# Gate and up products of a mixture of experts as three float32r products, with the weights laid out by partition and the rows turned one expert ahead

## The chip, the cores and the metric

One core of a Trainium2 chip runs the whole program. The metric is device microseconds of one execution; the times given are the median of three runs. The profile is of one execution, and its engines are named PE (TensorE), PEld (TensorE's weight loads), DVE (VectorE), ACT (ScalarE), POOL (GpSimd) and SP (SyncE). DMAs are issued by SP (queue q1) and, where rows are picked by an index, by POOL (queue q0).

## What is computed

One layer of a streaming encoder for 1024 prompt rows and 64 sample rows of 1024 values, all in float32: two groups of attention heads, an output projection, a layer norm, a mixture of 32 experts, and a second layer norm. Only the experts are touched. Each row h is given to two of the 32 experts, with a weight for each:

```python
hid = silu(einsum('td,edf->tef', t, w_g)) * einsum('td,edf->tef', t, w_u)   # d 1024, f 256, e 32
y   = einsum('tef,efd->td', hid * gate[..., None], w_d)
out = layer_norm(ALPHA * h + y)
```

The kernel computes for each expert only the rows that chose it, 2 x 1088 in all.

## The kernel before, in words

The kernel runs four stages one behind the other. Each engine has its own program, in the order in which it is written, and the engines meet only at semaphores (`wait_ge`, `then_inc`).

Stage 1 projects the rows, stage 2 computes the attention, stage 3 multiplies by the output weights, normalizes, and chooses experts. Stage 3 writes for each expert a list of 128 entries (row to read, row to write, weight); unused entries point out of bounds and move nothing. The products of stages 1 and 3 are already made of split operands: an operand is rounded to float32r (the high part), the rest is subtracted (the low part), and high x high, high x low and low x high are summed in PSUM (L629, L830).

Stage 4 goes through the 32 experts, eight to a loop body, and is what the change touches. For expert e:

- SP loads the list (`load_list`, L558) and the weights (`load_expert`, L410 to L414): gate and up, each 1 MB, into the two halves of `wgu`, and down, 1 MB, into `wdn`. Gate and up arrive in pieces of 256 values, down in pieces of 1024. There are four slots; a slot is loaded again when the down product of its last expert is done (`dn_made`).
- POOL gathers the expert's rows into `hg` (L1716), one of two buffers.
- PE turns the rows with eight transposes into PSUM banks 2 and 3 (`rows_turned`, L892). ACT copies one bank to `hgT`, DVE the other.
- PE multiplies `hgT` by `wgu` in eight float32 matmuls of 512 columns (`gate_up`, L902; the trace has two records for each).
- ACT takes silu of the gate half (L1184), DVE multiplies it by the up half into `hid` (L1567).
- PE turns `hid` (`hidden_turned`), DVE copies it to `hidT` (L1573), and PE multiplies by `wdn` in four float32 matmuls of 512 columns (`down`, L920).
- ACT and DVE each copy one half of the product, times the row's weight, into `y` (L958, L1579); POOL scatters it to `pair_d` (L1724).

The order on PE in iteration e is: turn the rows of e, down product of e - 2, turn the hidden rows of e - 1, gate and up of e. On POOL the order is gather of e, scatter of e - 3, and so on. Behind the stage the two rows of each token are loaded, added on PE, and normalized with `g2b` and `b2b`, which SP loads at the start of stage 4.

Of the kernel before, what the change touches and what calls it, by code (L numbers as in the profile page):

```python
# [55 lines left out]
SLOTS = 4  # L56
TABS = 8
# [82 lines left out]
def build(nc, a, out):  # L140
    with ExitStack() as ctx:  # L141
# [25 lines left out]
        ring_base = top[0]  # L167
        for s in range(2):
            wgu[s] = place(top, f"wgu{s}", [P, KD, 2 * FE])
            wdn[s] = place(top, f"wdn{s}", [P, FE // P, D])  # L170
# [93 lines left out]
        m4 = [region]  # L264
        hgT = [place(m4, f"hgT{p}", [P, KD, P]) for p in range(2)]
# [4 lines left out]
        g2b, b2b = place(m4, "g2b", [P, D]), place(m4, "b2b", [P, D])  # L270
# [3 lines left out]
        m6 = list(m5)  # L274
        w_o = place(m5, "w_o_sb", [P, KD, D])

        wgu[3] = place(m6, "wgu3", [P, KD, 2 * FE])
        wdn[3] = place(m6, "wdn3", [P, FE // P, D])
        hg = [place(m6, f"hg{p}", [P, D]) for p in range(2)]
        assert m6[0] <= m5[0]  # L280
# [3 lines left out]

        hi_base = (nc.sbuf_usable_end - KD * D * 4) // 64 * 64
        hi, hi1, hi2 = [hi_base], [hi_base], [hi_base]
        w_raw = place(hi1, "w_raw", [P, KD, D])
        w_ol = place(hi, "w_ol", [P, KD, D])
        wgu[2] = place(hi2, "wgu2", [P, KD, 2 * FE])
        wdn[2] = place(hi2, "wdn2", [P, FE // P, D])  # L290

# [5 lines left out]
        assert m5[0] <= hi_base  # L297
# [8 lines left out]
        names = """const_in lam_in lam_prod lam_exp lam_done x_made rope_in wuq_in wukv_in  # L306
# [7 lines left out]
            pre_made rows_done cnt_made swp_done before0  # L314
            hg_zero hgT_made hgT_copied gu_made silu_done hid_done hidT_made hidT_copied dn_made
            y_lo y_hi add_done fstat frstd fmul fin_done f_out sum_made sum_read fnorm ln2_in""".split()
        S = {n: sem(n) for n in names}
        x_in_s = [sem(f"x_in_s{p}") for p in range(2)]
        win_s = [sem(f"win_s{c}") for c in range(len(ZC))]
# [7 lines left out]
        w_s = [sem(f"w_s{s}") for s in range(SLOTS)]  # L327
# [3 lines left out]
        f_in = [sem(f"f_in{p}") for p in range(NF)]  # L331
# [20 lines left out]
        def _(sp):  # L352
# [54 lines left out]

            def load_expert(s, e):

                sp.dma_start(wgu[s][:, :, 0:FE], a["w_exp_gate"][0, bass.ds(e, 1)].rearrange(  # L410
                    "a (k p) f -> p (a k) f", p=P)).then_inc(w_s[s], 16)
                sp.dma_start(wgu[s][:, :, FE:2 * FE], a["w_exp_up"][0, bass.ds(e, 1)].rearrange(
                    "a (k p) f -> p (a k) f", p=P)).then_inc(w_s[s], 16)
                sp.dma_start(wdn[s][:], a["w_exp_down"][0, bass.ds(e, 1)].rearrange(  # L414
                    "a (k p) f -> p (a k) f", p=P)).then_inc(w_s[s], 16)

# [1399 lines left out]
```

## Time and profile before

| | |
|---|---|
| median of 3 runs | 1299.49 us (1294.39, 1299.49, 1302.13) |
| the profiled execution | span 1295.3 us from its first to its last instruction; the profile tells no other time of it, and what lies around the span is at most the 6.8 us to the slowest of the runs |
| PE busy | 1170.6 us, 90% of the span |
| PEld busy | 793.8 us, 61% |
| DVE busy | 549.1 us, 42% |
| ACT busy | 346.3 us, 27% |
| POOL busy | 199.5 us, 15% |
| moved by DMA | 204.02 MB in 174089 packets |
| costliest group | L902, gate and up, 512 matmul records, 226.9 us |
| stage 4 | about 857 to 1230 us; the last 65 us of the span are the second layer norm |

How to read it: a busy share over the whole span is a mean of four stages with different limits. A matmul's duration in the trace holds time in which the next one already runs, so the distance between two starts is what one costs. "PEclk" is the granted clock of TensorE as a share of 2.4 GHz, and "DMA" the mean busy share of the core's 16 DMA engines.

### The profile page before, as it was taken

Reading aid. Unit: us, or ns where it says so; the run is one execution under the profiler, and the core shown is the slowest. Engines: PE = TensorE matmul, PEld = TensorE weight load, DVE = VectorE, ACT = ScalarE, POOL = GpSimd, SP = SyncE. Lnnn points to the kernel's source line nnn. Section 1 sums busy time; section 2 is a strip of 40 time slices with the busy share of each in tenths; the row PEclk is TensorE's granted clock in tenths of the full one; section 3 lists DMA queues with packets and bytes.
Section 4 is the critical chain, followed back from the end, with each engine's and each line's share of the span. In section 5 each row is a group of like instructions: output and inputs, shape, how many; then the busy total and the mean of one; then the engine's idle time right before and its main releaser. Section 6 shows DMA issues by size and latency. Waiting matters only on the chain. (4 is left out here: it accounts for less than half of the span.)

```text
span 1295.3 us, 16601 instructions
## 1 busy us (share of the span) xinstructions
PE 1170.6 (90%) x5385; PEld 793.8 (61%) x5385; DVE 549.1 (42%) x1494; ACT 346.3 (27%) x787; POOL 199.5 (15%) x210
## 2 busy tenths in 40 slices
PE   5799999999599999999969999459999999999881
PEld 4588888888287878666648887334444444444330
DVE  2422222222256565788856787712211112221166
ACT  2312222222145454555542221101111111111111
POOL 0100000000061000000012432211111111111147
PEclk9799999999899999999979988679999999999986
DMA  8612222222791313111021111357999998889082
GB/s 274 204 39 87 87 87 86 86 79 70 183 339 41 79 39 100 61 60 61 1 71 50 66 65 52 111 181 272 340 353 339 322 331 304 307 312 320 25 316 98
DMA packets 174089, 204.02 MB, mean 158 GB/s; under 512 B 46032, under 2 KB 143760, under 8 KB 174032
## 3 DMA queue, kind: packets, MB, share of 16 engines
q1 hardware_dynamic: 164240, 185.42, 44.5%
q0 software_dynamic: 9792, 17.88, 3.7%
q8 instruction: 31, 0.51, 0.2%
q14 instruction: 26, 0.21, 0.1%
HBM read 171.75 MB, written 47.23 MB: 169 GB/s over the span
## 5 line engine op out<-in xcount | busy, mean ns | idle before, releaser
L902 PE MATMUL ps<-wgu,hgT 128*128 128x512 f32 x512 | 226.9, 596 | 1.5 <-DVE hgT L1561 1.5
L745 PE MATMUL ps<-hk,hq 64*128 64x512 f32 (+9 forms) x416 | 156.1, 502 | 8.5 <-DMA hv<-v_d 4.0
L902 PEld LDWEIGHTS ps<-wgu,hgT 128*128 128x128 f32 x512 | 95.4, 191 | 110.3 <-issue 110.3
L629 PE MATMUL ps<-w_in_sb,xT 128*128 128x512 f32 (+2 forms) x360 | 134.2, 373 | 9.5 <-DVE w_in_rest L1290 9.5
L629 PE MATMUL ps<-w_in_sb,xTl 128*128 128x512 f32 (+2 forms) x360 | 128.8, 358 | 0.0
L776 PEld LDWEIGHTS ps<-hv,pT 128*128 128x128 f32 (+2 forms) x936 | 115.3, 190 | 21.1 <-issue 8.8
L629 PE MATMUL ps<-w_in_rest,xT 128*128 128x512 f32 (+2 forms) x360 | 127.8, 355 | 0.0
L1083 ACT ACTIVATE pr<-ps,nmax 128x1024 f32<-128x1024 f32 (+5 forms) x144 | 102.7, 713 | 84.1 <-DVE nmax L1360 69.2
L776 PE MATMUL ps<-hv,pT 128*128 128x64 f32 (+5 forms) x936 | 121.3, 274 | 0.0
L920 PE MATMUL ps<-wdn,hidT 128*128 128x512 f32 x256 | 115.3, 593 | 1.1 <-DVE hidT L1573 1.1
L1360 DVE TENSOR_REDUCE nmax<-ps 128x1 f32<-128x1024 f32 (+5 forms) x144 | 104.3, 726 | 8.6 <-PE ps L745 4.2
L1567 DVE TENSOR_TENSOR hid<-sil,ps 128x256 f32<-128x256 f32 x32 | 13.5, 421 | 206.0 <-ACT sil L1184 206.0
L745 PEld LDWEIGHTS ps<-hk,hq 96*128 96x128 f32 (+3 forms) x416 | 63.8, 184 | 58.0 <-issue 38.6
L629 PEld LDWEIGHTS ps<-w_in_sb,xT 128*128 128x128 f32 x360 | 69.0, 192 | 20.9 <-DVE w_in_rest L1290 10.1
L629 PEld LDWEIGHTS ps<-w_in_rest,xT 128*128 128x128 f32 x360 | 69.2, 192 | 11.7 <-issue 2.2
L920 PEld LDWEIGHTS ps<-wdn,hidT 128*128 128x128 f32 x256 | 46.2, 190 | 47.7 <-issue 46.4
L629 PEld LDWEIGHTS ps<-w_in_sb,xTl 128*128 128x128 f32 x360 | 68.9, 191 | 9.5
L599 PE MATMUL ps<-const,pr 128*128 128x128 f32 (+2 forms) x468 | 71.0, 278 | 2.9 <-DVE pr L1375 2.9
L958 ACT ACTIVATE pT<-ps 128x512 f32<-128x512 f32 (+2 forms) x120 | 53.8, 459 | 72.0 <-PE ps L599 71.9
L1724 POOL DMA_INDIRECT pair_d<-y,tab x32 | 32.3, 1009 | 252.8 <-DVE y L1579 244.2
L1184 ACT ACTIVATE sil<-ps 128x256 f32<-128x256 f32 x32 | 12.3, 384 | 205.9 <-PE ps L902 205.9
L599 PEld LDWEIGHTS ps<-const,pr 128*128 128x128 f32 (+2 forms) x468 | 52.9, 147 | 20.1 <-issue 9.1
(178 smaller groups left out, 1534.1 us busy)
## 6 DMA issues: line engine op xcount, KB each, us to landing
wgu<-in_w_exp_gate SPq DMA_DIRECT2D x32, 1024.0 KB, 7.3
wgu<-in_w_exp_up SPq DMA_DIRECT2D x32, 1024.0 KB, 10.6
wdn<-in_w_exp_down SPq DMA_DIRECT2D x32, 1024.0 KB, 13.6
yy<-pair_d SPq DMA_DIRECT2D x8, 1024.0 KB, 12.5
w_in_raw<-in_w_in SPq DMA_DIRECT2D x3, 2048.0 KB, 10.2
x_in<-in_x_prompt SPq DMA_DIRECT2D x8, 512.0 KB, 3.2
w_raw<-in_w_out SPq DMA_DIRECT2D x1, 4096.0 KB, 14.9
xr<-in_x_prompt SPq DMA_DIRECT2D x8, 512.0 KB, 3.3
```

The lines of the kernel that those rows point to most:

```text
L599: return pe.transpose(ps[0:n, bank, col:col + R], src, const[0:R, C_ID:C_ID + R])
L629: mm = pe.matmul(ps[:, bank, 0:n], x[p][:, k, :].bitcast(F32R), w[:, k, c0:c0 + n].bitcast(F32R), start=k == 0 and i == 0, stop=k == KD - ...
L745: mm = pe.matmul(ps[0:R, 2 * pair + c0 // 512, 0:c1 - c0], hq[a.hp][m * DD:m * DD + width, a.i * P:a.i * P + R], hk[a.hp][m * DD:m * DD + ...
L776: mm = pe.matmul(ps[0:a.rows, 6 + a.p, 0:V], pT[a.p][0:w, b, 0:a.rows], hv[a.hp][0:w, vb, 0:V], start=b == 0, stop=b == a.blocks - 1)
L902: mm = pe.matmul(ps[:, p, :], hgT[p][:, k, :], wgu[w][:, k, :], start=k == 0, stop=k == KD - 1)
L920: mm = pe.matmul(ps[:, 5 + half, :], hidT[p][:, k, :], wdn[s % SLOTS][:, k, 512 * half:512 * (half + 1)], start=k == 0, stop=k == 1)
L958: return nc.scalar.activation(dst, src, ACT.Copy, scale=1.0 if scale is None else scale)
L1083: nc.scalar.activation(pr[a.p][m][0:a.rows, 0:a.keys], sc, ACT.Exp, bias=nmax[pair][0:a.rows, :], accum_out=psums[a.p6][m][0:a.rows, :]).t ...
L1184: nc.scalar.activation(sil[p][:], ps[:, p, 0:FE], ACT.Silu).then_inc(S["silu_done"], 1)
L1360: v.tensor_reduce(nmax[pair][0:a.rows, :], sc[:, 0:a.keys], AX.X, ALU.max, negate=True).then_inc(S["max_done"], 1)
L1567: v.tensor_tensor(hid[p][:], sil[p][:], ps[:, p, FE:2 * FE], ALU.mult).then_inc(S["hid_done"], 1)
L1724: g.indirect_dma_start(pair_d, bass.IndirectOffsetOnAxis(ap=tab[s][:, 1:2], axis=0), y[p][:], None, bounds_check=2 * TOK - 1, oob_is_err=F ...
```

## The change

Gate and up become three float32r products. ACT rounds the loaded `wgu` in four parts into `whi`, which has two buffers; DVE writes the rest, `wgu` less `whi`, over `wgu` itself, under the name `wlo`. ACT copies the turned rows, rounded, into `hgT` (both halves), and DVE the rest into `hgTl`. ACT also takes over the copy of `hidT`. PE waits for each of the four parts of the weights.

The host lays the weights out by partition: `w_gu` holds 16 KB in a row for each partition, gate and up together, and `w_dn` 8 KB. An expert is two loads instead of three. The slots of gate/up and of down are refilled separately, each behind its own wait.

The order on PE in iteration e becomes: turn the rows of e, turn the hidden rows of e - 2, gate and up of e - 1, down product of e - 2. `g2b` and `b2b` now share memory with a buffer of `whi`, and are loaded when the last gate and up product is done. Buffers move in SBUF, and the semaphores of two groups of loads are shared.

The diff, without the placement of buffers and the names of semaphores:

```diff
+            def load_gu(s, e):
+                sp.dma_start(wgu[s][:].rearrange("p k f -> p (k f)"),
+                             a["w_gu"][bass.ds(e, 1)].rearrange("a p f -> p (a f)")).then_inc(gu_s[s], 16)
+            def load_dn(s, e):
+                sp.dma_start(wdn[s][:].rearrange("p k f -> p (k f)"),
+                             a["w_dn"][bass.ds(e, 1)].rearrange("a p f -> p (a f)")).then_inc(dn_s[s], 16)
             def load_expert(s, e):
...
+                load_gu(s, e)
+                load_dn(s, e)
...
-            sp.wait_ge(S["cnt_made"], 1)
-            for dst, name in ((g2b, "ln2_g"), (b2b, "ln2_b")):
-                sp.wait_ge(S["rows_done"], NT + 1)
-                sp.dma_start(dst[:], a[name][0].partition_broadcast(P)).then_inc(S["ln2_in"], 16)
...
+            def refill(e, s, of):
+                sp.wait_ge(S["gu_made"], e - SLOTS + 1)
+                load_gu(s % SLOTS, of)
+                sp.wait_ge(S["dn_made"], e - SLOTS + 1)
+                load_dn(s % SLOTS, of)
             for s in range(SLOTS, TABS):
-                sp.wait_ge(S["dn_made"], s - SLOTS + 1)
-                load_expert(s % SLOTS, s)
+                refill(s, s, s)
             with sp.Fori(1, n * GROUPS) as g:
                 for s in range(TABS):
                     e = g * TABS + s
                     sp.wait_ge(y_s[s % 2], (e - TABS) // 2 * 16 + 16)
                     load_list(s, g)
-                    sp.wait_ge(S["dn_made"], e - SLOTS + 1)
-                    load_expert(s % SLOTS, (g % GROUPS) * TABS + s)
+                    refill(e, s, (g % GROUPS) * TABS + s)
+            sp.wait_ge(S["gu_made"], n * NE)
+            for dst, name in ((g2b, "ln2_g"), (b2b, "ln2_b")):
+                sp.dma_start(dst[:], a[name][0].partition_broadcast(P)).then_inc(S["ln2_in"], 16)
...
             def rows_turned(e, s):
                 p = s % 2
                 pe.wait_ge(hg_s[p], (e // 2 + 1) * 16)
                 need(pe, S["hgT_copied"], 2 * e)
+                need(pe, S["hgTl_made"], e)
...
-            def gate_up(e, s, g):
+            def gate_up(e, s):
                 p, w = s % 2, s % SLOTS
-                pe.wait_ge(w_s[w], (g * (TABS // SLOTS) + s // SLOTS + 1) * 48)
-                pe.wait_ge(S["hgT_copied"], 2 * e + 2)
+                pe.wait_ge(S["hgTl_made"], e + 1)
                 need(pe, S["hid_done"], e - 1)
-                for k in range(KD):
-                    mm = pe.matmul(ps[:, p, :], hgT[p][:, k, :], wgu[w][:, k, :], start=k == 0, stop=k == KD - 1)
+                for c in range(GU_PARTS):
+                    pe.wait_ge(S["wlo_made"], GU_PARTS * e + c + 1)
+                    for k in range(c * KD // GU_PARTS, (c + 1) * KD // GU_PARTS):
+                        for n, (x, wt) in enumerate(((hgT, whi[p]), (hgTl, whi[p]), (hgT, wlo[w]))):
+                            mm = pe.matmul(ps[:, p, :], x[p][:, k, :].bitcast(F32R), wt[:, k, :].bitcast(F32R),
+                                           start=k == 0 and n == 0, stop=k == KD - 1 and n == 2)
                 mm.then_inc(S["gu_made"], 1)
...
                     rows_turned(e, s)
                     if not first or s >= 2:
-                        down(e - 2, (s - 2) % TABS)
+                        hidden_turned(e - 2, (s - 2) % TABS)
                     if not first or s >= 1:
-                        hidden_turned(e - 1, (s - 1) % TABS)
-                    gate_up(e, s, g)
+                        gate_up(e - 1, (s - 1) % TABS)
+                    if not first or s >= 2:
+                        down(e - 2, (s - 2) % TABS, g if s >= 2 else g - 1)
...
+            def round_gu(e, s, trip, parts):                         # ACT
+                p, w = s % 2, s % SLOTS
+                if 0 in parts:
+                    act.wait_ge(gu_s[w], (trip * (TABS // SLOTS) + s // SLOTS + 1) * 16)
+                    need(act, S["gu_made"], e - 1)
+                for c in parts:
+                    k = slice(c * KD // GU_PARTS, (c + 1) * KD // GU_PARTS)
+                    copy(whi[p][:, k, :].bitcast(F32R), wgu[w][:, k, :]).then_inc(S["whi_made"], 1)
...
                     rows_copy(e, s)                                  # ACT, body of the loop
                     if not first or s >= 2:
+                        hidT_copy(e - 2, (s - 2) % TABS)
+                    if not (first and s == 0):
+                        round_gu(e, s, g, (0, 1))
+                    if not first or s >= 1:
+                        silu(e - 1, (s - 1) % TABS)
+                    if not (first and s == 0):
+                        round_gu(e, s, g, (2, 3))
+                    if not first or s >= 2:
                         y_copy(e - 2, (s - 2) % TABS)
-                    silu(e, s)
...
-                    rows_copy(e, s)                                  # DVE, body of the loop
+                    rest_of_rows(e, s)
+                    if not (first and s == 0):
+                        rest_of_gu(e, s, (0, 1))
+                    if not first or s >= 1:
+                        hidden(e - 1, (s - 1) % TABS)
+                    if not (first and s == 0):
+                        rest_of_gu(e, s, (2, 3))
                     if not first or s >= 2:
                         y_copy(e - 2, (s - 2) % TABS)
-                    if not first or s >= 1:
-                        hidT_copy(e - 1, (s - 1) % TABS)
-                    hidden(e, s)
```

Here `rest_of_rows` and `rest_of_gu` are DVE's subtractions, of 128x1024 for the rows and of four parts of 128x1024 for the weights. The comments that name an engine are added.

## Rows read from the trace of the kernel before

**Rows 1.** Stretches of stage 4: length, busy time (count), PEclk, DMA share, GB/s

```profile
950.00:1050.00 100.00, 100.00 (x300) 48.87 (x299) 18.65 (x34) 14.33 (x26) 17.95 (x18) 1.00 0.97 337
1050.00:1200.00 150.00, 150.00 (x450) 73.12 (x448) 29.59 (x54) 22.38 (x40) 26.35 (x26) 1.00 0.90 309
```

**Rows 2.** Timeline, one expert: start us, length us, engine, line, operation [idle before]

```profile
954.80 1.04 PE L599 MATMUL ps<-const,hg 128*128 128x128 f32 x8
...
955.00 0.38 ACT L1184 ACTIVATE sil<-ps 128x256 f32<-128x256 f32 x1 [6.27 <-PE ps L902]
...
955.67 3.60 PE L920 MATMUL ps<-wdn,hidT 128*128 128x512 f32 x8
...
959.11 0.38 PE L599 MATMUL ps<-const,hid 128*128 128x128 f32 x2
...
959.32 7.03 PE L902 MATMUL ps<-wgu,hgT 128*128 128x512 f32 x16
...
959.45 0.75 DVE L1579 TENSOR_SCALAR y<-ps,tab 128x512 f32<-128x512 f32 x1 [2.70 <-PE ps L920]
...
961.07 1.02 POOL L1724 DMA_INDIRECT pair_d<-y,tab  x1 [6.92 <-DVE y L1579]
...
964.54 1.01 POOL L1716 DMA_INDIRECT hg<-h_d,tab  x1 [2.45 <-DMA tab<-list_d]
...
966.19 1.04 PE L599 MATMUL ps<-const,hg 128*128 128x128 f32 x8
```

**Rows 3.** Tile hg, from 855 us: from the gather's issue to its landing

```profile
DMA to landing us min/median/max: 4.2/7.8/9.0
```

**Rows 4.** Timeline of PE, stage 3, the output projection

```profile
773.10 0.39 PE L830 MATMUL ps<-w_o_sb,mTl 128*128 128x512 f32 x1
...
774.70 0.39 PE L830 MATMUL ps<-w_o_sb,mT 128*128 128x512 f32 x1
```

**Rows 5.** Stretches around changes of the clock, stages 3 and 4

```profile
746.70:751.10 4.40, 4.16 (x37) 3.90 (x36) 2.78 (x5) 2.13 (x3) 1.90 (x4) 1.00 0.36 119
751.50:754.90 3.40, 3.40 (x10) 2.64 (x9) 3.33 (x6) 0.00 (x0) 1.54 (x1) 0.50 0.00 0
...
1220.70:1221.90 1.20, 0.09 (x2) 0.06 (x1) 1.08 (x2) 0.67 (x1) 0.00 (x0) 1.00 0.00 0
...
857.00:868.00 11.00, 10.13 (x26) 4.75 (x26) 1.28 (x4) 1.43 (x3) 1.18 (x2) 0.83 0.95 353
```

**Rows 6.** Chain that ended last: start us, us, what

```profile
1229.97 5.39 DMA yy<-pair_d
```

**Rows 7.** Groups by form, 50 to 130 us: count | busy us, mean ns

```profile
L958 ACT ACTIVATE xT<-ps 128x1024 fp32r<-128x1024 f32 x3 | 3.1, 1032 | 1.4 <-PE ps L599 1.4
...
L1296 DVE TENSOR_TENSOR xTl<-ps,xT 128x1024 fp32r<-128x1024 f32 x3 | 3.7, 1221 | 11.2 <-ACT xT L958 11.2
```

**Rows 8.** Timeline of POOL, early in stage 4

```profile
881.16 1.02 POOL L1724 DMA_INDIRECT pair_d<-y,tab  x1 [12.37 <-DVE y L1579]
882.48 1.02 POOL L1716 DMA_INDIRECT hg<-h_d,tab  x1 [0.31 <-issue]
```

**Rows 9.** Stretches in which only loads run: 4 KB and 1 KB pieces

```profile
1234.00:1244.00 10.00, 8.60 (x15) 3.75 (x16) 2.66 (x4) 0.00 (x0) 0.00 (x0) 0.72 1.03 416
882.50:885.00 2.50, 2.50 (x7) 1.14 (x6) 0.00 (x0) 0.00 (x0) 1.00 (x1) 1.00 1.00 340
```

**Rows 10.** DMA queues, 863 to 1228 us: packets, MB, share of 16 engines

```profile
q0 software_dynamic: 8725, 16.73, 12.1%
```

**Rows 11.** Timeline of SP, one batch of loads

```profile
1153.18 0.37 SPq L410 DMA_DIRECT2D wgu<-in_w_exp_gate  x1
...
1154.27 1.16 SPq L414 DMA_DIRECT2D wdn<-in_w_exp_down  x1
```

**Rows 12.** DMA issues of 1153 to 1155 us: count, median us to landing

```profile
wdn<-in_w_exp_down SPq DMA_DIRECT2D x1, 1024.0 KB, 13.4
```

**Rows 13.** DMA issues of the whole execution

```profile
hk<-dkT_d SPq DMA_DIRECT2D x4, 640.0 KB, 4.7
```

More of the change, by code:

```diff
@@ L56 @@
 SLOTS = 4
+GU_PARTS = 4
 TABS = 8
@@ L264, in build @@
         m4 = [region]
+        hg = [place(m4, f"hg{p}", [P, D]) for p in range(2)]
         hgT = [place(m4, f"hgT{p}", [P, KD, P]) for p in range(2)]
@@ L296, in build @@
         frs = [place(m5, f"frs{t}", [P, 1]) for t in range(NF)]
-        assert m5[0] <= hi_base
+        m6 = [m5[0]]
+        w_o = place(m5, "w_o_sb", [P, KD, D])
+        hi_base = m5[0]
+        w_raw = place([hi_base], "w_raw", [P, KD, D])
+        w_ol = place([hi_base], "w_ol", [P, KD, D])
+        whi[0] = place(m6, "whi0", [P, KD, 2 * FE])
+        for s in range(2, SLOTS):
+            wlo[s] = place(list(m6), f"wlo{s}", [P, KD, 2 * FE])
+            wgu[s] = place(m6, f"wgu{s}", [P, KD, 2 * FE])
+            wdn[s] = place(m6, f"wdn{s}", [P, FE // P, D])
         m7, m8 = [ring_base], [hi_base]
@@ L326, in build @@
         ent_s = [sem(f"ent_s{p}") for p in range(2)]
-        w_s = [sem(f"w_s{s}") for s in range(SLOTS)]
+        gu_s = [sem(f"gu_s{s}") for s in range(SLOTS)]
+        dn_s = [sem(f"dn_s{s}") for s in range(SLOTS)]
         tab_s = [sem(f"tab_s{s}") for s in range(TABS)]
@@ L330, in build, with f_value @@
         y_s = [sem(f"y_s{p}") for p in range(2)]
-        f_in = [sem(f"f_in{p}") for p in range(NF)]
+        load_s = [sem(f"load_s{p}") for p in range(NF)]
+        win_s, f_in = load_s[:len(ZC)], load_s
+        def f_value(t):
+            return 32 if t < len(ZC) else 16
         late_s = sem("late_s")
@@ L919, in down @@
                     for k in range(2):
-                        mm = pe.matmul(ps[:, 5 + half, :], hidT[p][:, k, :], wdn[s % SLOTS][:, k, 512 * half:512 * (half + 1)],
+                        mm = pe.matmul(ps[:, 5 + half, :], hidT[p][:, k, :], wdn[w][:, k, 512 * half:512 * (half + 1)],
                                        start=k == 0, stop=k == 1)
@@ L1175, in rows_copy, with hidT_copy @@
                 p = s % 2
-                act.wait_ge(S["hgT_made"], 2 * e + 1)
                 need(act, S["gu_made"], e - 1)
-                copy(hgT[p][:, 0:4, :], ps[:, 2, :].rearrange("p (k r) -> p k r", r=P)).then_inc(S["hgT_copied"], 1)
+                for half in range(2):
+                    act.wait_ge(S["hgT_made"], 2 * e + 1 + half)
+                    copy(hgT[p][:, 4 * half:4 * half + 4, :].bitcast(F32R),
+                         ps[:, 2 + half, :].rearrange("p (k r) -> p k r", r=P)).then_inc(S["hgT_copied"], 1)
+            def round_gu(e, s, trip, parts):
+                p, w = s % 2, s % SLOTS
+                if 0 in parts:
[4 more added lines that the diff above has]
+                    copy(whi[p][:, k, :].bitcast(F32R), wgu[w][:, k, :]).then_inc(S["whi_made"], 1)
+            def hidT_copy(e, s):
+                p = s % 2
+                act.wait_ge(S["hidT_made"], e + 1)
+                need(act, S["dn_made"], e - 1)
+                copy(hidT[p][:].rearrange("p k r -> p (k r)"), ps[:, 4, 0:2 * P]).then_inc(S["hidT_copied"], 1)
             def silu(e, s):
@@ L1595, in _ @@
             ins.then_inc(S["hg_zero"], 1)
+            rest_of_gu(0, 0, range(GU_PARTS))
+            ve_.wait_ge(S["swp_done"], 1)
+            n = ve_.value_load(more[0:1, 0:1], min_val=0, max_val=SWEEPS - 1) + 1
             body4(0, True)
@@ L1786, in rope_table, with expert_layout, rows @@
     return np.concatenate(cols, 1).astype(np.float32)
+def expert_layout(gate, up, down):
+    def rows(w):
+        w = np.asarray(w)[0]
+        return w.reshape(NE, w.shape[1] // P, P, w.shape[2]).transpose(0, 2, 1, 3)
+    gu = np.concatenate([rows(gate), rows(up)], axis=3)
+    return {"w_gu": gu.reshape(NE, P, KD * 2 * FE), "w_dn": rows(down).reshape(NE, P, FE // P * D)}
 _OUTS = [("y_prompt", (1, SEQ, D)), ("y_sample", (1, DEC, D)),
```

83 lines of the change are left out of this document (39 added, 44 removed).

## The prediction

> **What bounds the kernel now.** I read the table of stretches first: from 950 to 1200 us TensorE is busy in every microsecond at the full clock, and the DMA engines 0.97 and later 0.90 of the time [rows 1]. The change touches nothing else, so the question is what ends a period of that stage, the experts. In the timeline of one expert [rows 2] the reader is to see TensorE's four blocks back to back: eight transposes of the gathered rows (954.80 to 955.67, 0.87 us), the down product of two experts back (to 959.11, 3.44), two transposes of the hidden rows (0.21), and 16 matmul records of gate and up (959.32 to 966.19, 6.87). They sum to 11.39 us, the whole period; 32 of them are about 365 us. TensorE bounds the stage, and the DMA engines are close behind.
>
> Second, what has slack: the gather of the row list. It starts at 964.54 [rows 2], lands 7.8 us later in the median (4.2 to 9.0) [rows 3], so at 972.3, and TensorE turns those rows one period after 966.19, at 977.6. Some 5 us are spare.
>
> **TensorE's part.** A gate and up product of eight float32 matmuls (two records each) becomes 24 float32r ones. The same form, three products of split operands with 512 columns, stands in the output projection: seven starts from 773.10 to 774.70 are 0.229 us apart [rows 4]. 24 x 0.229 = 5.49 against 6.87: 1.38 us less in each expert, 44 us in 32. The iteration is then 0.87 + 0.21 + 5.49 + 3.44 = 10.0 us. Both ends: the rate depends on the clock alone, so 0.229 is the low end and twice that the high one (for the time that the clock rival gives).
>
> At the start, gate and up of expert 0 now stand behind the turning of expert 1's rows; the clock there is 0.83 in the mean of 857 to 868 us [rows 5]. I take 2 us lost (0 to 4). At the end, the last down product stands behind the same copies as before. The ln2 rows, 1 MB, are loaded during the last down products instead of at the start: nothing either way, since the copies and scatters behind them last longer than the 5.4 us that a load of 1 MB took [rows 6]. So without a stall: 44 - 2 = 42 us.
>
> **ScalarE and VectorE.** Each expert adds four ScalarE copies of 128x1024 (about 1.03 each) and four VectorE subtractions (1.22) [rows 7], and one more VectorE subtraction for the rows. With what they do already that is about 7 us on each, inside 10: no bound by themselves. Gate and up of an expert are only multiplied in the next iteration, over 5 us behind the last subtraction. But the order on each queue has a price. Silu starts 0.20 us after the gate and up product ends and takes 0.38 [rows 2]; then ScalarE makes parts 2 and 3 (to 1.66 and 2.72 after that end), VectorE subtracts them (to 2.95 and 4.18), and only behind these stands VectorE's copy of y, 0.75 us [rows 2]. It ends 4.98 after gate and up, so 1.54 us after the down product that it reads.
>
> **The wait that I expect to take over.** The down product moves from the front of an iteration to its end. Its y copies, the scatter behind them and, on the same GpSimd queue, the next gather move with it. Scatter starts 0.87 us after the y copy (960.20 to 961.07) [rows 2], the gather 1.32 after the scatter (881.16 to 882.48, where no list is awaited) [rows 8]. So the gather of expert e+1 starts 1.54 + 0.87 + 1.32 = 3.73 us after the down product that closes iteration e-1, and TensorE wants those rows when iteration e is over, 10.0 us after the same point. It must land within 6.3 us. The median now is 7.8 [rows 3].
>
> SyncE makes it worse. Its queue holds gate/up, then down, of each expert, each behind its own wait. Down's slot comes free at the end of an iteration, and everything queued behind that wait (the next list and the next 2 MB of gate and up) leaves at the same moment: 3 MB go out in one batch, 2 to 4 us ahead of scatter and gather. How long does the batch last? A load that finds the queues empty (1 MB, 1229.97) takes 5.39 us, and a running one moves 416 GB/s [rows 6, 9]; 1.05 MB are 2.5 us, so 2.9 are the start. 3.15 MB at 416 are 7.6. A scatter and a gather move 16.73 MB / 64 each [rows 10], 0.52 MB together, 1.3 us. With 0.3 to the issue the queues are empty 0.3 + 2.9 + 7.6 + 1.3 = 12.1 us after the down product. The same sum for a batch of before (1153.18 issued, 2 MB in 1 KB packets at 340 GB/s [rows 9], 1 MB at 416) gives 2.9 + 6.2 + 2.5 + 1.3, so 1166.1; its last load landed at 1154.27 + 13.4 = 1167.7 [rows 11, 12]. The last engine is 1.6 us later than the mean one: up to 13.7.
>
> So G, from the down product to rows landed, is 3.73 + 4.2 = 7.9 with free queues, 11.5 at the median landing, 12.1 to 13.7 if the rows land last of the batch. The new weight packets are larger than any load of the stage has; the nearest, 640 KB in rows of 5 KB, landed in 4.7 [rows 13], that is 1.8 us behind the start or 360 GB/s, so they may also be slower (weights 8.7 instead of 7.6). I take a landing of 8.7, between median and maximum and nearer to the maximum since a whole batch is ahead: G = 12.4.
>
> A gather is issued two iterations ahead of its use, so two periods last 10.0 + G: P = (10.0 + 12.4) / 2 = 11.2, a stall of 1.2 us a period (or 2.4 in every second one). It binds from expert 4 to 30, 27 times; the first have no batch and the last no loads. 27 x 1.2 = 32 us of the 42 are given back. What is left: -10 us.
>
> **The sum.** The profiled execution has a span of 1295.3 us, and the median of the three runs is 4.2 above it. 1295.3 - 10 = 1285.5, and with the same 4.2: **1290 us**. With a landing at the median, 7.8, P is 10.8 and the time 1279; with G = 13.0 P is 11.5 and the time 1298. That is the forecast's own range.
>
> **Rivals.**
> *No stall, 1258 us.* If the engines serve the rows ahead of the large weight packets, a gather lands in 6.3 us or less and all 42 us stay. For it: 4.2 us with free queues. Against it: the median of 7.8, with queues as full. The Trainium skill (DMA: Bandwidth & Descriptors, Queues, rings and completion order) says that each engine goes round its queues and drains a whole packet of several descriptors from one before it switches; by that a gather could be through in one turn, and this rival would be the result. No row here parts one engine from another.
>
> *The slowest engine sets the landing, 1298 to 1310.* The lists fill about the first 68 of 128 partitions (2176 entries over 32 experts). If an engine serves fixed partitions, some carry twice the mean of rows, and G is 13.4 to 13.7, P about 11.8: 27 x 1.8 = 48 us of stall against the 42, 1306. For it: the 1.6 us above [rows 11, 12]. The Trainium skill (DMA: Bandwidth & Descriptors, The descriptor swizzle) gives a fixed set of eight partitions to each engine, partitions 0 to 63 to one half of the engines; the spread of 1.6 us agrees. Against it: the gathers of before landed in 9.0 us at most [rows 3], and here they would need 9.7 to 10.
>
> *The clock falls, slower: 1312.* Where TensorE does 4.4 us of transposes and narrow products (746.7 to 751.1) the granted clock is 0.50 for the 3.4 us behind it; after 1.1 us idle at 1220.7 it stays at 1.00 [rows 5]. If stalls come as 2.4 us in every second iteration, with 1.08 us of transposes behind them that is 3.5, between the two. Each fall makes 3.4 us run at half speed, 1.7 lost; 13 of them 22 us. It decides from a stall of about 2.5 us on, and makes -10 into +12.
>
> **Chances.** Forecast 0.45, no stall 0.13, slowest engine 0.22, clock 0.18, others 0.02. A measurement of this kernel can't tell 0.5% (6.5 us) from no change. The forecast lies two thirds on the faster side, one third within; the slowest engine half within, half slower; the clock slower but for a little. Faster 0.30 + 0.13 + 0.01 = 0.44, same 0.15 + 0.11 + 0.01 = 0.27, slower 0.29. The range leaves out most of the no-stall case and the end of the clock's: 1262 to 1317. The forecast's own is 1279 to 1298.
>
> **What would show it.** Gate and up records 0.23 us apart show TensorE's step. The wait for the gathered rows ahead of the transposes of L599 in most iterations, one to two and a half microseconds each, shows the stall; none shows the first rival. The gather's start about 3.7 us after the down product's end, and its landing near 8.7, show the two halves of G; the weights landing together with it, that they compete. A clock of 0.50 inside the stage shows the third rival. I am wrong if TensorE waits for the weights' low parts instead (ScalarE or VectorE late), or if the stage's period is not half of 10.0 plus G.

## The result and the profile after

The kernel after took 1317.28 us in the median of 20 runs (1301.62 to 1330.13), the kernel before 1299.57 in the median of 20: 18 us more. The ratio is 1.0086, interval 1.0061 to 1.0111: slower by 0.9%, 11 us (the ratios here leave out runs in a slower state, six of the 20 of after, which the medians hold, so this one is smaller than that of the two medians). The forecast was 1290, in a range of 1262 to 1317. The median lies 0.3 us beyond the end of that range, and on the wrong side of before.

The two answers of the table of stretches that stand against [rows 1]: length, busy time of PE, PEld, DVE, ACT and POOL (count), PEclk, DMA share, GB/s.

```profile
950.00:1050.00 100.00, 87.59 (x355) 60.71 (x354) 59.56 (x59) 52.10 (x76) 19.25 (x17) 0.98 0.86 316
1050.00:1200.00 150.00, 130.90 (x514) 91.01 (x513) 84.90 (x86) 75.67 (x111) 29.30 (x24) 0.95 0.80 293
```

TensorE, busy in every microsecond before, is now idle for 12 to 13% of the stage, at a clock that is not always full, and the DMA engines are less busy than before, not more. Nothing is busy all the time any more: that is the sign of a chain of waits. The groups of the page name it (the last column is the idle time ahead of the group and what ended it):

```profile
L1623 DVE TENSOR_TENSOR wlo<-wgu,whi 128x1024 fp32r<-128x1024 f32 x128 | 150.9, 1221 | 15.9 <-ACT whi L981 15.9
L981 ACT ACTIVATE whi<-wgu 128x1024 fp32r<-128x1024 f32 x128 | 128.3, 1059 | 0.0
L614 PE MATMUL ps<-const,hg 128*128 128x128 f32 x256 | 40.0, 307 | 60.3 <-DMA hg<-h_d,tab 60.3
```

The rounding and the subtractions cost what was reckoned (1.06 and 1.22 us each), and no gate and up product waits for them (the groups of L920 show no idle time). The turning of the gathered rows waits 60.3 us for the gather. One expert in the timeline, the counterpart of [rows 2]:

```profile
955.18 3.60 PE L940 MATMUL ps<-wdn,hidT 128*128 128x512 f32 x8
...
958.94 0.33 SPq L422 DMA_DIRECT2D wdn<-in_w_dn  x1
959.10 0.74 DVE L1636 TENSOR_SCALAR y<-ps,tab 128x512 f32<-128x512 f32 x1
959.67 0.33 SPq L569 DMA_DIRECT2D tab<-list_d  x1
960.19 0.33 SPq L417 DMA_DIRECT2D wgu<-in_w_gu  x1
...
960.61 1.07 PE L614 MATMUL ps<-const,hg 128*128 128x128 f32 x8 [1.83 <-DMA hg<-h_d,tab]
960.72 1.02 POOL L1785 DMA_INDIRECT pair_d<-y,tab  x1 [9.51 <-DVE y L1636]
...
962.04 1.02 POOL L1777 DMA_INDIRECT hg<-h_d,tab  x1 [0.31 <-issue]
...
962.20 0.39 PE L920 MATMUL ps<-wlo,hgT 128*128 128x512 f32 x1
...
962.43 0.40 PE L920 MATMUL ps<-whi,hgT 128*128 128x512 f32 x1
...
972.76 1.06 PE L614 MATMUL ps<-const,hg 128*128 128x128 f32 x8 [1.83 <-DMA hg<-h_d,tab]
```

The down product ends at 958.78. SyncE then issues 3 MB within 1.7 us, the y copy ends 1.06 us behind it, the scatter leaves at 960.72, the gather at 962.04, 3.26 us behind the down product. TensorE does its work from 960.61 to 970.92, 10.3 us with the modelled end of the last product (from start to start an iteration without a wait is 10.04, below), and waits 1.83 us for that gather, until 972.76. The products' starts are 0.23 us apart. From tile hg, against [rows 3]:

```profile
DMA to landing us min/median/max: 3.8/10.1/11.2
```

Of the span of this profile (1320.9 us, 25.6 above before's), 20 us at half speed stand in the attention, around 354 us, which the change doesn't touch. A second profile of the same kernel, below, has only 3.4 us there: they belong to that execution. So stages are compared by the second profile too: from the first turning of rows to the end of the last down product it is 371.1 us before, 389.5 and 393.4 in the two profiles of after.

**Taking the clock out.** The rows show two levels, 1.00 and 0.50, so the mean granted clock c of a run tells how long it ran at half speed: 2 x (1 - c) x span. Its span less half of that time is nearly the same for all runs of a kernel: 1234 us for after with a standard deviation of 1.7, while its times differ by 28. For 37 runs of before (the first two groups below) it is 1226.1, with a deviation of 1.3. So +8 us are the kernel's own, and the rest is the clock: 162 us at half speed in the median of after, 145 in that of before, 8.5 us of time. The sum counts half of every microsecond at half speed as lost, also where TensorE waits in it, so it is an estimate. The stage by itself comes near it: in the two profiles of after it is 18.4 and 22.3 us longer than before, with 25 and 31 us more at half speed, so 6 and 7 us are its own. The table uses both. The period is the mean distance of two turnings of rows, experts 8 to 30; G the mean from the down product's end to the rows' turning.

| kernel | us, median | ratio to before (interval) | period | G | us at half speed | span less half of them |
|---|---|---|---|---|---|---|
| before | 1298.8 | | 11.4 | | 145 | 1226.1 |
| after | 1317.3 | 1.0086 (1.0061 to 1.0111) | 12.19 | 13.75 | 162 | 1234.2 |
| after_again | 1318.3 | | 12.44 | 14.12 | 166 | 1233.4 |
| layout_alone | 1294.6 | 0.9947 (0.9920 to 0.9974) | 11.4 | | 127 | 1227.9 |
| old_layout | 1285.3 | 0.9874 (0.9776 to 0.9973) | 10.81 | 11.47 | 145 | 1208.8 |
| pieces_4k | 1309.4 | 1.0039 (0.9995 to 1.0082) | 11.75 | 13.21 | 163 | 1226.0 |
| spread_rows | 1300.7 | 1.0046 (1.0017 to 1.0075) | 11.76 | 13.07 | 148 | 1223.4 |
| gu_ahead | 1295.2 | 0.9964 (0.9926 to 1.0002) | 10.91 | 11.60 | 167 | 1213.2 |
| filled_wait | 1305.9 | 1.0056 (1.0025 to 1.0086) | 11.92 | 13.67 | 129 | 1237.4 |
| gather_early | 1267.7 | 0.9717 (0.9657 to 0.9778) | 10.73 | | 135 | 1196.0 |
| early_lists | 1252.6 | 0.9685 (0.9592 to 0.9778) | 10.08 | | 129 | 1186.1 |
| early_lists_spread | 1251.5 | 0.9629 (0.9557 to 0.9702) | 10.08 | | 127 | 1185.5 |

(Kernels ran in three groups, each with its own runs of before, whose medians were 1299.98, 1295.30 and 1300.15; the ratios are to these, that of after to 20 runs with a median of 1299.57.)

### The profile page after: what moved, and what is told of

Same layout as the page of the kernel before. It is cut to its first block and busy times, and to the rows that moved or that the text cites. A ratio compares the mean times of both kernels' runs of the same rounds, so it can differ in the third digit from the quotient of the medians.

```text
span 1320.9 us, 17564 instructions
## 1 busy us (share of the span) xinstructions
PE 1149.5 (87%) x5641; PEld 854.4 (65%) x5641; DVE 703.5 (53%) x1590; ACT 491.7 (37%) x979; POOL 208.6 (16%) x210
## 5 line engine op out<-in xcount | busy, mean ns | idle before, releaser
L760 PE MATMUL ps<-hk,hq 64*128 64x512 f32 (+9 forms) x416 | 160.5, 513 | 8.0 <-ACT pr L1106 3.8
L1623 DVE TENSOR_TENSOR wlo<-wgu,whi 128x1024 fp32r<-128x1024 f32 x128 | 150.9, 1221 | 15.9 <-ACT whi L981 15.9
L981 ACT ACTIVATE whi<-wgu 128x1024 fp32r<-128x1024 f32 x128 | 128.3, 1059 | 0.0
L791 PE MATMUL ps<-hv,pT 128*128 128x64 f32 (+5 forms) x936 | 125.8, 280 | 0.0
L920 PE MATMUL ps<-whi,hgT 128*128 128x512 f32 x256 | 105.9, 413 | 0.0
L920 PE MATMUL ps<-whi,hgTl 128*128 128x512 f32 x256 | 102.7, 401 | 0.0
L920 PE MATMUL ps<-wlo,hgT 128*128 128x512 f32 x256 | 102.1, 399 | 0.0
L614 PE MATMUL ps<-const,hg 128*128 128x128 f32 x256 | 40.0, 307 | 60.3 <-DMA hg<-h_d,tab 60.3
L614 PEld LDWEIGHTS ps<-const,hg 128*128 128x128 f32 x256 | 32.9, 158 | 82.1 <-issue 55.4
L1614 DVE TENSOR_TENSOR hgTl<-ps,hgT 128x1024 fp32r<-128x1024 f32 x32 | 39.2, 1224 | 83.4 <-ACT hgT L981 83.4
L644 PEld LDWEIGHTS ps<-w_in_sb,xT 128*128 128x128 f32 x360 | 68.6, 191 | 20.5 <-DVE w_in_rest L1344 9.7
L1785 POOL DMA_INDIRECT pair_d<-y,tab x32 | 32.4, 1011 | 303.0 <-DVE y L1636 257.9
## 6 DMA issues: line engine op xcount, KB each, us to landing
wgu<-in_w_gu SPq DMA_DIRECT2D x32, 2048.0 KB, 10.7
w_in_raw<-in_w_in SPq DMA_DIRECT2D x3, 2048.0 KB, 10.2
```

Of the source, the lines that this page charges most:

```text
L614: return pe.transpose(ps[0:n, bank, col:col + R], src, const[0:R, C_ID:C_ID + R])
L644: mm = pe.matmul(ps[:, bank, 0:n], x[p][:, k, :].bitcast(F32R), w[:, k, c0:c0 + n].bitcast(F32R), start=k == 0 and i == 0, stop=k == KD - ...
L760: mm = pe.matmul(ps[0:R, 2 * pair + c0 // 512, 0:c1 - c0], hq[a.hp][m * DD:m * DD + width, a.i * P:a.i * P + R], hk[a.hp][m * DD:m * DD + ...
L791: mm = pe.matmul(ps[0:a.rows, 6 + a.p, 0:V], pT[a.p][0:w, b, 0:a.rows], hv[a.hp][0:w, vb, 0:V], start=b == 0, stop=b == a.blocks - 1)
L920: mm = pe.matmul(ps[:, p, :], x[p][:, k, :].bitcast(F32R), wt[:, k, :].bitcast(F32R), start=k == 0 and n == 0, stop=k == KD - 1 and n == 2)
L981: return nc.scalar.activation(dst, src, ACT.Copy, scale=1.0 if scale is None else scale)
```

## The experiments

**1. gather_early: is it the gather's place on GpSimd's queue?** The gather goes one place ahead.

```diff
                     gather(e, s, gr + 1)
-                    if not first or s >= 3:
-                        scatter(e - 3, (s - 3) % TABS)
+                    if not first or s >= 4:
+                        scatter(e - 4, (s - 4) % TABS)
```

> The kernel after, with GpSimd's order changed by one place: the gather of expert e stands ahead of the scatter of e - 4 instead of e - 3, so it no longer waits for the down product that ends two iterations before its use. Theory (the gather's place on the queue behind the y copy and the scatter sets the period): the gather starts at the beginning of an iteration, some 10 us sooner, the wait of TensorE for gathered rows goes from about 45 us in the steady part of the stage to under 5, the period falls from 12.1 to 10.2 us, and the time falls by some 25 x 1.9 = 48 us, from 1317 to 1262 to 1275, a ratio to before of 0.97 to 0.98. Rival (the period is set by something else, the DMA queues' throughput or ScalarE and VectorE): the period stays above 11.5 and the time above 1300. Rival on the clock: if the falls of the granted clock inside the stage come from the stalls, none is left inside it.

1267.65 us, ratio 0.9717: 48 us were expected, and 50 came in the medians, 48 by the two ratios. The wait and the period fell less than expected (11.0 us instead of under 5, 10.73 instead of 10.2). The gather no longer stands behind a down product, and most periods are 10.0 to 10.1. Eight of 31 are longer than 10.6, and one fall of the clock is left. What the gather waits for now is in tile hg, from 855 us:

```profile
  DMA tab<-list_d: 137.7, 21
...
  PE ps L614: 11.0, 9
...
DMA to landing us min/median/max: 4.2/9.1/13.4
```

138 us of waiting for lists, and 11.0 us, in nine waits, in which TensorE still waits for rows. The list leaves behind the down load on SyncE's queue.

**2. pieces_4k: is it the size of the weights' pieces?** The weights are laid out in pieces of 4 KB.

```diff
-                sp.dma_start(wgu[s][:].rearrange("p k f -> p (k f)"),
-                             a["w_gu"][bass.ds(e, 1)].rearrange("a p f -> p (a f)")).then_inc(gu_s[s], 16)
+                sp.dma_start(wgu[s][:].rearrange("p (c k) f -> p c (k f)", c=4),
+                             a["w_gu"][bass.ds(e, 1)].rearrange("a c p f -> p (a c) f")).then_inc(gu_s[s], 16)
...
-                sp.dma_start(wdn[s][:].rearrange("p k f -> p (k f)"), ...
+                sp.dma_start(wdn[s][:], a["w_dn"][bass.ds(e, 1)].rearrange("a k p f -> p (a k) f")).then_inc(dn_s[s], 16)
```

> The kernel after, with the weights laid out so that every piece of a load is 4 KB (gate and up in four pieces for a partition instead of one of 16 KB, down in two instead of one of 8 KB); the number of loads and all orders stay. Theory A (the rows take turns with pieces of weights, one for one, so 16 KB pieces let a 4 KB row through only every 0.6 to 0.7 us): the gather lands in about 7 to 8 us instead of 10.1, G falls from 14.0 to about 11, the period to 10.5, the time from 1317 to about 1275 to 1285. Theory B (the bytes that were issued ahead set the landing, whatever their pieces): the landing stays at 10 us or more, the period at 12, the time at 1310 to 1325.

The landing fell from 10.1 to 9.7 us, the period to 11.75, the time to 1309.4; with the clock taken out, 8 us. Theory A in the form written (one for one) wanted 7 to 8 us: missed. Theory B wanted no change: nearly so.

**3. old_layout: the other end of the piece sizes.** The kernel after, with the weights loaded as before: gate and up as two loads in pieces of 1 KB, down in pieces of 4 KB. The diff shows gate and up.

```diff
-                sp.dma_start(wgu[s][:].rearrange("p k f -> p (k f)"),
-                             a["w_gu"][bass.ds(e, 1)].rearrange("a p f -> p (a f)")).then_inc(gu_s[s], 16)
+                for n, name in enumerate(("w_exp_gate", "w_exp_up")):
+                    sp.dma_start(wgu[s][:, :, n * FE:(n + 1) * FE], a[name][0, bass.ds(e, 1)].rearrange(
+                        "a (k p) f -> p (a k) f", p=P)).then_inc(gu_s[s], 16)
```

> The kernel after with the weights laid out as before: gate and up as two loads in 1 KB pieces, down in 4 KB pieces; products and orders of after. Theory A (rows take turns with pieces one for one, so against 1 KB pieces a 4 KB row gets four fifths of an engine): the gather lands in about 8 us instead of 10.1, G is about 11.5, the period 10.8, the time 1275 to 1290, though the weights themselves land later. Theory B (bytes ahead): 1 KB pieces move at 340 instead of 416 GB/s, the landing is 10 us or more, the time 1310 to 1335.

1285.3 us, inside what theory A gave. Tile hg from 855 us, then two stretches:

```profile
  PE ps L615: 20.2, 15
...
DMA to landing us min/median/max: 4.5/7.8/9.4
```

```profile
950.00:1050.00 100.00, 95.03 (x396) 65.48 (x395) 65.54 (x66) 57.95 (x86) 21.80 (x19) 1.00 1.02 349
1050.00:1150.00 100.00, 92.66 (x384) 64.09 (x383) 64.34 (x65) 56.67 (x83) 24.61 (x20) 1.00 0.96 327
```

The landing is 7.8 us again, the median of before [rows 3], and the wait for rows falls from 60.3 to 20.2 us. So the change's layout by itself costs 32 us in the median, 27 by the two ratios (four runs of old_layout, so its interval is wide) and 25 with the clock taken out: by each count more than the change lost (18, 11 and 8).

**4. layout_alone: the same layout in the kernel before.** Gate and up as one load of 16 KB pieces, down as one of 8 KB pieces, all else as before.

```diff
-                sp.dma_start(wgu[s][:, :, 0:FE], a["w_exp_gate"][0, bass.ds(e, 1)].rearrange(
...
+                sp.dma_start(wgu[s][:].rearrange("p k f -> p (k f)"),
+                             a["w_gu"][bass.ds(e, 1)].rearrange("a p f -> p (a f)")).then_inc(w_s[s], 16)
```

> The kernel before, with only the layout of the expert weights changed: gate and up as one load of 16 KB pieces, down as one of 8 KB pieces, products and orders as before. Both theories: time within 0.5% of before, since the gather has 5 us to spare there. Theory A: the gather's median landing rises from 7.8 to 10 us or more. Theory B: it stays at 7 to 8, since the same bytes stand ahead.

Tile hg from 855 us:

```profile
DMA to landing us min/median/max: 4.1/10.2/12.1
```

From 7.8 to 10.2 by the layout alone, with the same bytes in the same order: theory A's direction, against B. Every period stays at 11.4 us, since the gather's 5 spare us cover it. The time is 0.5% lower, but with the clock taken out 2 us higher: the runs have less time at half speed (127 us against 145). In the two profiles the stage holds 6 us of it in either kernel, and where the runs save it is not shown.

What happens on the queues can be read from the DMA view of short stretches (packets, MB, share of 16 engines; q1 carries the weights, q0 the rows). Kernel after, 963 to 969 us, while gate and up come in:

```profile
q1 hardware_dynamic: 293, 2.12, 91.4%
q0 software_dynamic: 78, 0.28, 11.4%
```

Kernel after, 969 to 972 us, when they are in:

```profile
q0 software_dynamic: 208, 0.40, 34.2%
q1 hardware_dynamic: 17, 0.03, 3.0%
```

Kernel before, 965.5 to 967.5 us, rows beside pieces of 1 KB:

```profile
q1 hardware_dynamic: 378, 0.39, 55.5%
q0 software_dynamic: 134, 0.40, 50.2%
```

In the first of these stretches no row moves before 965.0 us, 4.3 us behind the scatter's issue; in before the first one moves 4.4 us behind it. So the share to compare is that of 965 to 969 us: beside 16 KB pieces the rows got 17% of the engines' time, the weights 81%. Beside the 4 KB pieces of pieces_4k (990.5 to 995.5 us) they got 36%, beside the 1 KB pieces of old_layout (1011 to 1015 us) 44%, and in before 50%. From the first row of a scatter to the last one of the gather behind it the rows took 6.5 us in after, 5.4 in pieces_4k and 3.9 in old_layout, in the median. With small pieces the rows overtake the weights; with large ones they come in behind them, in a tail in which most engines have nothing to do. Turns of one row for one piece would give the rows a fifth, a half and four fifths of an engine; the shares over all 16 engines are near that beside 16 KB and well under it beside 1 KB. How an engine shares its turns exactly stays open, and the 9.7 us of the 4 KB case fit neither theory as written. Nor is the size of the pieces parted from the number of loads in the old layout, where gate and up are two.

**5. spread_rows: do half of the engines set the landing?** Each list is loaded as two halves, to the even and to the odd partitions.

```diff
-                sp.dma_start(tab[s][:], list_d[bass.ds(sweep * P, P), bass.ds(e, 1), :].rearrange(
-                    "p a w -> p (a w)")).then_inc(tab_s[s], 16)
+                for half in range(2):
+                    sp.dma_start(tab[s][half::2, :], list_d[bass.ds(sweep * P + 64 * half, 64), bass.ds(e, 1), :].rearrange(
+                        "p a w -> p (a w)")).then_inc(tab_s[s], 16)
```

> The kernel after, with each list loaded by two DMAs so that its entries 0 to 63 go to the even partitions and 64 to 127 to the odd ones; a list's 68 or so rows then lie over all 128 partitions instead of the first 68. In the trace of after the 16 engines' landings of a gather fall into two groups of eight, 1.7 us apart. Theory S (the rows of a gather and of a scatter load only half of the engines, and these set the landing): the two groups close up, the landing falls by about 1.5 us, G from 13.8 to about 12.3, the period by 0.75, the time by 20 us to 1285 to 1298. Rival (the lag is of the queue, not of the engines that hold the rows): landing and time as after, 1305 to 1325.

The median landing went from 10.1 to 9.4 us, the period down by 0.43, the time with the clock taken out by 11 us: about half of what theory S gave. A plainer case is the pair early_lists and early_lists_spread (below), where the gather meets the 16 KB pieces from the start. Each of the 16 engines reports its own landing; of the gathers of experts 8 to 27, in us behind the issue, in the median:

| | 8th engine | 9th engine | last engine | landing in the trace, median |
|---|---|---|---|---|
| early_lists | 5.3 | 9.0 | 11.2 | 11.2 |
| early_lists_spread | 5.8 | 6.3 | 8.1 | 8.1 |

With the list in the first partitions the engines fall into eight early and eight late ones, nearly 4 us apart; with the rows spread the gap is gone and the landing 3 us shorter. For a transfer to all 128 partitions the Trainium skill says the same (DMA: Bandwidth & Descriptors, The descriptor swizzle): one half of the engines writes partitions 0 to 63, the other half the rest. The trace agrees, with 5.3 us for the 8th engine and 9.0 for the 9th.

**6. gu_ahead: is it that 3 MB leave at once?** SyncE issues gate and up of e ahead of the down load of e - 1.

```diff
-                    refill(e, s, (g % GROUPS) * TABS + s)
+                    refill_gu(e, s, (g % GROUPS) * TABS + s)
+                    if s:
+                        refill_dn(e - 1, s - 1, (g % GROUPS) * TABS + s - 1)
...
```

> The kernel after, with SyncE's order changed: the gate and up load of expert e stands ahead of the down load of e - 1, so it goes out when the gate and up product that frees its slot ends, 3.4 us before the down product, instead of 1.3 us behind it. Theory B (3 MB in one batch ahead of the rows): 2 MB leave 4.6 us sooner, the rows land in about 6 to 7.5 us instead of 10.1, G is 9.5 to 11, the period 10.2 to 10.5, the time 1265 to 1285. Theory A alone gives much the same, since the 16 KB pieces are then mostly through when the rows start. If the gather's landing has nothing to do with the weights, it stays at 10 and the time at 1310 to 1325.

The landing fell to 8.2 us, G to 11.60, the period to 10.91, and with the clock taken out 21 us went. The direction was right, the size too hopeful: a landing of 6 to 7.5, G of 9.5 to 11 and a time of at most 1285 were expected. The median, 1295.2, holds 167 us at half speed.

**7. filled_wait: what do the falls of the clock cost?** Matmuls of constants fill part of TensorE's wait.

```diff
+            def fill():
+                for k in range(2):
+                    pe.matmul(ps[:, 7, 0:384], const[:, C_ID:C_ID + P], const[:, 0:384], start=True, stop=True)
...
+                    if not first or s >= 3:
+                        fill()
                     rows_turned(e, s)
```

> The kernel after with two float32 matmuls of constants (384 columns, into a PSUM bank that nobody reads then, some 1.3 us together) on TensorE ahead of the turning of each expert's rows from expert 3 on, where TensorE waits 1.6 us a period in the mean. Behind the down product's signal, so y copies, scatter and gather start as in after. Theory (falls of the granted clock cost time of their own): the five falls inside the stage (20 us at half speed) go or become two at most, the period goes from 12.2 to 11.9, which is half of 10.0 and 13.8, and the time falls by 5 to 10 us. Rival (stall and falls are one and the same wait, the falls hidden in it, or not caused by it): the period stays at 12.1 to 12.3 and the time within 3 us of after. If the added matmuls delay the stage itself, the time is 10 us or more above.

One period in the timeline of TensorE (what stands in brackets is what is left of the wait), and then two stretches:

```profile
1000.26 3.59 PE L944 MATMUL ps<-wdn,hidT 128*128 128x512 f32 x8
1003.69 1.45 PE L934 MATMUL ps<-const 128*128 128x384 f32 x4
1006.04 1.06 PE L614 MATMUL ps<-const,hg 128*128 128x128 f32 x8 [0.90 <-DMA hg<-h_d,tab]
```

```profile
950.00:1050.00 100.00, 95.62 (x381) 64.24 (x380) 57.35 (x58) 51.82 (x75) 16.22 (x16) 1.00 0.87 317
1050.00:1150.00 100.00, 96.23 (x389) 64.72 (x388) 58.44 (x59) 51.51 (x76) 17.53 (x18) 1.00 0.81 296
```

From expert 2 on no fall is left inside the stage, G is as in after (13.67), and the period is 11.92, as expected. With work that computes nothing the stage is 383.8 us long, against 389.5 and 393.4 in the two profiles of after: 6 and 10 us less, which is what was expected. The times alone show it less clearly: the median is 11 us lower (1305.9 against 1317.3), but the ratios (1.0056 and 1.0086) are 4 us apart and their intervals overlap. With the clock taken out filled_wait is 3 us above after; whether that is a cost of the filling or the estimate's error is not shown. In after the falls stand behind the longer stalls: of ten stalls of 2.6 to 3.5 us four were followed by one, as was one of 2.07, and none of the six of 1.5 to 1.8. One of these falls, in the table of stretches of the kernel after:

```profile
1057.20:1064.00 6.80, 5.84 (x19) 5.10 (x20) 3.24 (x3) 3.36 (x5) 1.53 (x2) 0.50 1.00 387
```

**8. after_again: how much of the profile belongs to one execution?**

> The kernel after once more, for a second profile of it and for the same chip as the run beside it. In the first, 20 of the 24 us at half speed around 354 us (the attention, which the change doesn't touch) have no counterpart in before. If they belong to that execution: 3.4 us there in this one, and the first turning of stage 4 at about 848 to 854 instead of 861.7 us. If they belong to the kernel: 23.9 us again. Either way four to eight falls inside the stage and a period of 12.0 to 12.2 us; time 1302 to 1330.

1318.3 us; 3.4 us at half speed around 354 us, the first turning of rows at 846.4 instead of 861.7, a period of 12.44 (12.0 to 12.2 were expected) with seven falls inside the stage (27 us at half speed; five and 20.5 us in the first profile). What is said of stage 4 holds in both; the attention's 20 us belong to one.

**9. early_lists and early_lists_spread: a version that is faster than both kernels.** The edits of gather_early and gu_ahead, and the list of expert e loaded ahead of the weights of e - 1.

```diff
                     load_list(s, g)
-                    refill(e, s, (g % GROUPS) * TABS + s)
+                    refill_gu(e - 1, (s - 1) % TABS, of(g, s - 1))
+                    refill_dn(e - 2, (s - 2) % TABS, of(g, s - 2))
...
-                    if not first or s >= 3:
-                        scatter(e - 3, (s - 3) % TABS)
+                    if not first or s >= 4:
+                        scatter(e - 4, (s - 4) % TABS)
```

> The kernel after with the gather one place ahead of the scatter (as in gather_early), gate and up's load ahead of the down load (as in gu_ahead), and the list of expert e loaded ahead of both instead of behind them. In gather_early GpSimd still waited 138 us for lists, and nine iterations still stalled for 11 us in sum. Theory (the list's place on SyncE's queue sets what is left): the wait for lists goes, the period is 10.0 to 10.2 throughout, the time 1252 to 1262. Rival (what is left is the DMA engines' throughput, 3.7 MB in 10 us): stalls of 5 us or more in sum stay, the time 1262 to 1270.

> As early_lists, with the rows over all partitions as in spread_rows. If the engines that hold the rows are what is left: another 2 to 8 us less than early_lists. If the gather is then early enough in any case: the same within 0.3%, or some us more for the eight added list loads at the start.

1252.6 and 1251.5 us, 3.2 and 3.7% faster than before. Stretches of early_lists, then two turnings of rows in its timeline:

```profile
950.00:1050.00 100.00, 100.00 (x418) 70.06 (x417) 69.50 (x71) 61.09 (x90) 28.98 (x20) 1.00 0.97 371
1050.00:1150.00 100.00, 100.00 (x418) 70.07 (x417) 69.41 (x70) 60.66 (x90) 28.84 (x20) 1.00 0.89 343
```

```profile
1005.13 1.04 PE L625 MATMUL ps<-const,hg 128*128 128x128 f32 x8
...
1015.17 1.04 PE L625 MATMUL ps<-const,hg 128*128 128x128 f32 x8
```

TensorE is busy throughout at the full clock, these two turnings are 10.04 us apart (10.08 in the mean), and no fall and no wait is left in this stretch. The DMA engines move 371 GB/s, so the 316 that they moved in after were not their bound. The gather lands later than in after (11.2 us in the median) and it costs nothing: it leaves 6.9 us ahead of the down product instead of 3.2 behind it. Spreading the rows shortens the landing by 3 us and the time by nothing that can be told.

## Why the prediction was wrong, by its own steps

- **TensorE's part held.** 0.229 us a product was taken, 0.23 measured; an iteration of 10.0, 10.04 measured (10.08 in the mean). Without a stall 42 us were to go; early_lists is 40 us below before with the clock taken out, 39 from the first turning to the last down product. It measured 1252.6 where the text had 1258 for a kernel without a stall.
- **ScalarE and VectorE held.** About 7 us of a period each were reckoned; early_lists shows 6.1 and 6.95 of 10.
- **The wait that takes over held,** in its place and in what it does to the period. The gather starts 3.2 us behind the down product (3.73 reckoned: the y copy ends 1.06 us behind it, not 1.54). Half of 10.0 plus G gives 11.9, 11.5, 10.8 and 10.7 for the G of after, spread_rows, gu_ahead and old_layout; measured are 12.19, 11.76, 10.91 and 10.81, the excess largest where the clock falls most. Without any fall, in filled_wait, 11.92 stands against 11.8. That agreement alone would prove little: G is read off TensorE, between the same products as the period, so half of 10.0 plus G comes out whatever it waits for. What shows the gather to be the cause is gather_early, which changes only the order on GpSimd's queue, and that the period follows the landing: 10.0 plus the 3.2 plus the median landing, halved, is 11.7, 11.3, 10.7 and 10.5 for the same four, 0.2 to 0.5 us under what was measured, of which 0.1 is the 0.23 us from landing to turning.
- **The step that failed is "I take a landing of 8.7": it was 10.1.** In after the 16 engines have landed 8.7 us behind the issue in their mean, and the last one 10.1. The prediction's sum of bytes (queues empty 12.1 us after the down product, so 8.9 behind the gather's real start) told when the average engine is done, and TensorE waits for the last. The text had this as a bound ("up to 13.7" for G; 13.75 measured) and as a rival, the slowest engine, at 1306 and P of 11.8, and gave it half the chance of the forecast. That the 8.7 taken equals the measured mean is luck: it was picked between the median and the maximum of before. Two causes stand behind the lag: the layout, which moves the landing by 2.3 to 2.4 us in either kernel (old_layout against after, layout_alone against before), and the rows on half of the engines. The prediction's sum had treated the larger pieces as perhaps a slower load (8.7 instead of 7.6 us) and not as what the rows must get past. That the late engines of a batch are those that hold the rows was argued from a lag of 1.6 us in a load of weights; early_lists and early_lists_spread show it. With its own "landing at the median, 7.8", the prediction gave P of 10.8 and 1279; old_layout has that landing, 10.81 and 1285.
- **The clock was a rival, and it acted as an addition.** 13 falls and 22 us were reckoned for it, with the forecast's stall otherwise unchanged; five to seven falls came, and the median holds 17 us more at half speed than before's, 8.5 us. A stall of about 2.5 us was taken as the point from which it decides; in the two profiles falls also stand behind stalls of 2.0, 2.1 and 2.3 us, and six of the ten longer ones in the first had none.
- **The no-stall rival fell** in after, by the wait itself. The rule it cited, of engines that drain a whole packet of several descriptors from one queue before they switch (the Trainium skill, DMA: Bandwidth & Descriptors, Queues, rings and completion order), could by the prediction's reading have let a gather through in one turn. Here the rows got 17% of the engines' time beside 16 KB pieces and needed 6.5 us from the first to the last, and this measurement decides against that reading.

The balance: 1290, plus 27 x 0.68 = 18 us for G of 13.75 instead of 12.4 (half of the difference a period), plus 8.5 us for the clock, is 1316.5; measured 1317.3. Its first part agrees with the +8 us that are left with the clock taken out. The second is less sure: by the ratio after stands at 1310.7, which leaves 3 us for it. And two errors worked against each other: had the gather not started half a microsecond earlier than reckoned, the stall would have been some 7 us longer (27 x 0.5 / 2). The term mis-sized is the landing; the falls came on top.

## What to carry to other kernels

Work that is moved behind another product takes along everything that is queued behind it: here a gather, which one place earlier on its queue is worth 48 us by the ratios, and with its list and the weights early 52. Where an engine waits for a transfer, reckon the last DMA engine and not the mean one: which engines hold the bytes, and what stands ahead of them. Larger pieces made a load faster here (416 GB/s in 4 KB pieces, 340 in 1 KB ones [rows 9]) and held up the small transfer that had to pass it (10.1 us beside 16 KB pieces, 7.8 beside 1 KB). Where that transfer left early enough, in early_lists, its 11.2 us cost nothing.

## What was not expected of the hardware

- The same gather beside the same bytes lands in 7.8 us where the weights come in 1 KB pieces and in 10.1 to 10.2 where they come in 16 KB pieces, in two kernels with different products and orders; 4 KB pieces gave 9.7.
- The times of one kernel differ by up to 28 us, and nearly all of it is time at half speed: span less half of that time stays within a deviation of 0.8 to 3 us in each kernel of the table.
- Filling a stall with matmuls of constants took every later fall of the clock out of the stage and made it 6 to 10 us shorter.
